# A mixture of experts whose weight chunks 0 to 4 are staged and copied by GpSimd

## The edit

Chunks 0 to 4 of an expert now land in five places of their own, and GpSimd copies each to the place where TensorE reads it, for every block anew. The loads of the next expert's chunks 0 to 4 wait for the last block's copies and no longer for TensorE's use. The bias row is issued behind chunk 4, where it was issued ahead of chunk 0. The scatter of the block before stands behind chunk 0 of the first products (behind chunk 3 in block 1); VectorE makes the pick tables and the gates of the slots at the head of the block, ahead of the activation, and waits for the bias row ahead of turning the gathered tokens. Tables and rows that lay where the new places are move to other buffers, and the final norm's row is loaded after expert 1. Chunks 0 to 4 of expert 0 are all among the early loads.

```diff
-        ST = sb("ST", [P, 64])
+        LAST_ROWS = sb("LAST_ROWS", [P, D])
+        ST = LAST_ROWS[:, 0:64]
...
+        STAGED = 5
         expert_weights = BIG[:, 0:12 * 2048].rearrange("p (c n) -> p c n", c=12)
+        staged = BIG[:, 12 * 2048:(12 + STAGED) * 2048].rearrange("p (c n) -> p c n", c=STAGED)
         chunk_landed = [ctx.enter_context(nc.semaphore(f"expert_chunk{c}_landed")) for c in range(12)]
 
         def load_expert_chunk(sp, e, c):
+            dst = staged[:, c, :] if c < STAGED else expert_weights[:, c, :]
             if c < 8:
-                src, dst = t["w1_2"].rearrange("e d f -> (e d) f")[bass.ds(e * D + c * P, P), :], expert_weights[:, c, :]
+                src = t["w1_2"].rearrange("e d f -> (e d) f")[bass.ds(e * D + c * P, P), :]
             else:
                 src = t["w2_2"].rearrange("e f d -> (e f) d")[bass.ds(e * D + (c - 8) * 2 * P, 2 * P), :].rearrange("(p j) n -> p (j n)", p=P)
-                dst = expert_weights[:, c, :]
             sp.dma_start(dst, src).then_inc(chunk_landed[c], 16)
 
         free_slot = (ws.first["w_out_2"] + 2) % SLOTS
-        early_chunks = [2 * free_slot, 2 * free_slot + 1, *range(6, 12)]
-
-        w_router = BIG[:, 12 * 2048:12 * 2048 + KT * 32].rearrange("p (k e) -> p k e", k=KT)
+        early_chunks = [*range(STAGED), *(c for c in range(STAGED, 12) if c >= 6 or c // 2 == free_slot)]
...
+                    def load_behind(last, e, row):
+
+                        for c in range(STAGED):
+                            sp.wait_ge(loop["chunk_copied"], last * STAGED + (c + 1))
+                            load_expert_chunk(sp, e, c)
+                        sp.wait_ge(loop["bias_used"], last + 1)
+                        load_bias1(sp, row)
+                        for c in range(STAGED, 12):
+                            sp.wait_ge(used, last * 12 + (c + 1))
+                            load_expert_chunk(sp, e, c)
 
                     sp.wait_ge(loop["first_blocks_ready"], 1)
                     last = sp.value_load(first_blocks[0:1, :], min_val=0, max_val=LAT // SLOT - 1)
-                    sp.wait_ge(loop["bias_used"], last + 1)
-                    load_bias1(sp, slice(1, 2))
-                    for c in range(12):
-                        sp.wait_ge(used, last * 12 + (c + 1))
-                        load_expert_chunk(sp, 1, c)
+                    load_behind(last, 1, slice(1, 2))
+                    sp.wait_ge(loop["bias2_scaled"], 1)
+                    sp.dma_start(norm_rows, t["final_norm_w_2"].partition_broadcast(P)).then_inc(S["late_loaded"].sem, 16)
                     sp.wait_ge(loop["plan_copied"], 1)
                     loads = sp.value_load(plan[4:5, 0:1], min_val=K, max_val=E)
                     with sp.Fori(2, loads) as i:
                         e = sp.value_load(plan[1:2, bass.ds(i, 1)], min_val=0, max_val=E - 1)
                         last = sp.value_load(plan[2:3, bass.ds(i, 1)], min_val=0, max_val=MAX_BLOCKS)
-                        sp.wait_ge(loop["bias_used"], last + 1)
-                        load_bias1(sp, bass.ds(e, 1))
-                        for c in range(12):
-                            sp.wait_ge(used, last * 12 + (c + 1))
-                            load_expert_chunk(sp, e, c)
+                        load_behind(last, e, bass.ds(e, 1))
...
+                @block.gpsimd
+                def _(pool):
+                    passed = SM[:, 704:704 + STAGED]
+
+                    def copy_staged(c):
+                        nc.gpsimd.tensor_copy(W[:, c, :], staged[:, c, :]).then_inc(loop["chunk_copied"], 1)
+
+                    pool.wait_ge(*done[7])
+                    for c in range(STAGED):
+                        pool.wait_ge(chunk_landed[c], 16)
+                        copy_staged(c)
+                    n = trips(pool)
+                    with pool.Fori(1, n) as i:
+                        load = pool.value_load(plan[0:1, bass.ds(i, 1)], min_val=0, max_val=E - 1)
+                        for c in range(STAGED):
+                            pool.wait_ge(chunk_landed[c], load * 16 + 16)
+                            pool.wait_ge(used, i * 12 + (c - 11))
+                            nc.gpsimd.tensor_tensor(passed[:, c:c + 1], ones[:, 0:1], ones[:, 0:1], ALU.add)
+                            copy_staged(c)
...
-                            pe.wait_ge(chunk_landed[c], load * 16 + 16)
+                            if c < STAGED:
+                                pe.wait_ge(loop["chunk_copied"], i * STAGED + (c + 1))
+                            else:
+                                pe.wait_ge(chunk_landed[c], load * 16 + 16)
...
+                    def products_and_scatter(i, load, behind=0):
+                        def scatter_between(c):
+                            if c == behind:
+                                scatter_last(i)
+
+                        first_products(i, load, beside=scatter_between)
...
-                    first_products(1, load)
-                    scatter_last(1)
+                    products_and_scatter(1, load, behind=3)
                     gather_next(1)
                     second_products(1, load)
 
                     load = pe.value_load(plan[0:1, 2:3], min_val=0, max_val=E - 1)
-                    first_products(2, load)
-                    pe.wait_ge(loop["bias2_scaled"], 1)
-                    for a in range(2):
-                        for g in range(4):
-                            ins = nc.tensor.matmul(PS[:, g, a * 256:a * 256 + 256], gates_by[0:E, a * P:(a + 1) * P], bias2[0:E, g * 256:g * 256 + 256],
-                                                   start=False, stop=False, skip_group_check=True)
-                    ins.then_inc(loop["bias2_added"], 1)
-                    pe.wait_ge(loop["bias2_added"], 1)
-                    scatter_last(2)
+                    add_second_bias()
+                    products_and_scatter(2, load)
                     gather_next(2)
                     second_products(2, load)
                     n = trips(pe)
                     with pe.Fori(3, n) as i:
                         load = pe.value_load(plan[0:1, bass.ds(i, 1)], min_val=0, max_val=E - 1)
-                        first_products(i, load)
-                        scatter_last(i)
+                        products_and_scatter(i, load)
...
-                    tables(lambda x: 10 + x)
-                    dve.wait_ge(*at("late_loaded", 32))
+                    dve.wait_ge(*at("late_loaded", 16))
                     nc.vector.tensor_tensor(bias2[0:E, :], bias2[0:E, :], gain_rows[0:E, :], ALU.mult).then_inc(loop["bias2_scaled"], 1)
                     n = trips(dve)
                     with dve.Fori(1, n) as i:
-                        activation(i)
                         load = load_of(i + 1)
+                        tables(lambda x: i * 10 + x)
+                        dve.wait_ge(loop["scattered"], i)
+                        gates_of_slots(0)
+                        spread_slots(i, 4)
+                        activation(i, 8)
+                        dve.wait_ge(bias_landed, load * 16 + 16)
                         turn_gathered(i + 1)
-                        dve.wait_ge(bias_landed, load * 16 + 16)
-                        gates_of_slots(0)
                         lay_bias()
-                        dve.wait_ge(loop["scattered"], i)
-                        spread_slots(i)
-                        tables(lambda x: i * 10 + (10 + x))
                         outputs(i)
```

More of the change, by code:

```diff
@@ L2052, in layers_and_experts_kernel @@
         window_layer(3, False)
+        STAGED = 5
         expert_weights = BIG[:, 0:12 * 2048].rearrange("p (c n) -> p c n", c=12)
+        staged = BIG[:, 12 * 2048:(12 + STAGED) * 2048].rearrange("p (c n) -> p c n", c=STAGED)
         chunk_landed = [ctx.enter_context(nc.semaphore(f"expert_chunk{c}_landed")) for c in range(12)]
         def load_expert_chunk(sp, e, c):
+            dst = staged[:, c, :] if c < STAGED else expert_weights[:, c, :]
             if c < 8:
-                src, dst = t["w1_2"].rearrange("e d f -> (e d) f")[bass.ds(e * D + c * P, P), :], expert_weights[:, c, :]
+                src = t["w1_2"].rearrange("e d f -> (e d) f")[bass.ds(e * D + c * P, P), :]
             else:
                 src = t["w2_2"].rearrange("e f d -> (e f) d")[bass.ds(e * D + (c - 8) * 2 * P, 2 * P), :].rearrange("(p j) n -> p (j n)", p=P)
-                dst = expert_weights[:, c, :]
             sp.dma_start(dst, src).then_inc(chunk_landed[c], 16)
         free_slot = (ws.first["w_out_2"] + 2) % SLOTS
-        early_chunks = [2 * free_slot, 2 * free_slot + 1, *range(6, 12)]
-        w_router = BIG[:, 12 * 2048:12 * 2048 + KT * 32].rearrange("p (k e) -> p k e", k=KT)
+        early_chunks = [*range(STAGED), *(c for c in range(STAGED, 12) if c >= 6 or c // 2 == free_slot)]
+        masks_at = consts_at["cos"][0]
+        w_router = CONST[:, masks_at:masks_at + KT * 32].rearrange("p (k e) -> p k e", k=KT)
```

(57 more changed lines are left out.)

## What the kernel has to compute

```python
logits = (xt @ w_router + b_router)
top_v, top_e = lax.top_k(logits, TOP_K)          # TOP_K = 4, 32 experts
gates = jax.nn.softmax(top_v, axis=-1)
...
def expert_block(args):
    xb, e = args
    return clamped_swiglu(xb @ w1[e] + b1[e]) @ w2[e] + b2[e]
...
y = jnp.zeros((T, D), h.dtype).at[row_tok].add(yb * row_gate[:, None])
```

## Where the time went without the edit

| what | value |
|---|---|
| time, median of 3 | 2311.32 us |
| profiled execution, its own time | 2313.27 us |
| its span | 2311.5 us |
| TensorE busy | 2186.8 us (95%) |
| VectorE busy | 1360.3 us (59%) |
| ScalarE busy | 622.2 us (27%) |
| GpSimd busy | 101.7 us (4%) |
| HBM read | 567.19 MB |
| granted TensorE clock, mean | 0.992 |

### One profiled run, no edit

How to read it: one execution, slowest core, us unless ns; L and a number is a source line. 1 busy time by engine, 2 the same in 40 slices (tenths; PEclk the granted TensorE clock), 3 DMA queues, 4 the chain that set the end, 5 groups by cost and what they waited for, 6 DMA issues and landing times. The chain is left out here.

```text
span 2311.5 us, 53432 instructions
## 1 busy us (share of the span) xinstructions
PE 2186.8 (95%) x22199; PEld 1398.5 (61%) x22200; DVE 1360.3 (59%) x2861; ACT 622.2 (27%) x1591; POOL 101.7 (4%) x234
## 2 busy tenths in 40 slices
PE   8999899999999999999999899899899889989987
PEld 3546685478744578777878656466456446645644
DVE  4989468453895663636745464555465555646455
ACT  3018442443221363336343311111111111111112
POOL 0001000000000051002001000000000000000000
PEclk9999999999999999999999999999999999999999
DMA  9670035301477103331240699989989998998997
GB/s 400 247 290 34 1 146 191 110 1 43 176 267 277 39 2 109 110 110 38 74 160 24 237 401 419 421 348 421 421 364 421 421 421 364 421 422 367 421 421 297
DMA packets 109778, 569.59 MB, mean 246 GB/s; under 512 B 11600, under 2 KB 13136, under 8 KB 50928
## 3 DMA queue, kind: packets, MB, share of 16 engines
q1 hardware_dynamic: 109680, 568.28, 61.4%
HBM read 567.19 MB, written 1.05 MB: 246 GB/s over the span
## 5 line engine op out<-in xcount | busy, mean ns | idle before, releaser
L3061 PE MATMUL PS<-BIG,PW 128*32 128x256 f32 x9216 | 527.2, 381 | 53.6 <-DMA BIG<-in_w 48.0
L3061 PEld LDWEIGHTS PS<-BIG,PW 128*32 128x32 f32 x9216 | 292.8, 110 | 286.0 <-DMA BIG<-in_w 102.7
L3097 PE MATMUL PS<-BIG,PW 128*32 128x256 f32 x4608 | 255.5, 379 | 0.0
L3310 DVE TENSOR_SCALAR PW<-PS 128x512 f32<-128x512 f32 x36 | 24.9, 692 | 337.9 <-PE PS L3061 337.9
L3097 PEld LDWEIGHTS PS<-BIG,PW 128*32 128x32 f32 x4608 | 149.6, 110 | 99.2 <-DVE PW L3319 0.4
L2921 ACT ACTIVATE PW<-PW 128x512 f32<-128x512 f32 x36 | 22.7, 630 | 672.3 <-DVE PW L3310 671.9
L386 DVE SCALAR_TENSOR_TENSOR BIG<-BIG,COND_ROWS 128x1024 f32<-128x1024 f32 x128 | 153.3, 1220 | 24.2 <-DMA BIG<-in_w_ada_columns 23.9
L1148 PE MATMUL PS<-HT,BIG 128*128 128x512 f32 (+1 forms) x448 | 152.0, 501 | 0.0
L2909 ACT ACTIVATE PW<-BIG,MOD,GAIN 128x64 f32<-128x64 f32 x296 | 102.2, 428 | 160.4 <-DVE BIG L3236 160.4
L1148 PEld LDWEIGHTS PS<-HT,BIG 128*128 128x128 f32 x448 | 85.1, 190 | 65.3 <-issue 60.3
L3325 DVE SCALAR_TENSOR_TENSOR HT<-HT,SM 128x1024 f32<-128x1024 f32 x72 | 91.6, 1273 | 45.9 <-DMA BIG<-in_b_rows 44.6
(11 more groups left out here) (544 smaller groups left out, 3185.8 us busy)
## 6 DMA issues: line engine op xcount, KB each, us to landing
BIG<-in_w SPq DMA_DIRECT2D x384, 1024.0 KB, 20.0
BIG<-in_l_w_ada_columns SPq DMA_DIRECT2D x40, 1024.0 KB, 7.2
BIG<-in_l_w_in SPq DMA_DIRECT2D x19, 2048.0 KB, 8.0
BIG<-in_w_ada_columns SPq DMA_DIRECT2D x24, 1024.0 KB, 7.0
BIG<-in_l_w_out SPq DMA_DIRECT2D x8, 2048.0 KB, 8.4
BIG<-in_w_in SPq DMA_DIRECT2D x7, 2048.0 KB, 7.9
BIG<-in_l_w_ada SPq DMA_DIRECT2D x4, 2048.0 KB, 18.2
BIG<-in_w_out SPq DMA_DIRECT2D x2, 2048.0 KB, 7.8
```

The lines of the kernel that those rows point to most:

```text
L3061: ins = nc.tensor.matmul(part_of(4 + half, g, u).rearrange("p (k x) -> p k x", x=64), xt[:, u, c, :], columns[:, :, g, :], start=False, st ...
L3097: ins = nc.tensor.matmul(part_of(7, g, u), at_[:, u, k, :], W[:, 8 + k // 2, k % 2 * D + g * 256:k % 2 * D + g * 256 + 256], start=(k == 0 ...
```

## On the chip

Change in run time: +2.5%.

The changed kernel takes 2369.77 us (median of 4 runs, 2367.13 to 2375.7), against 2312.45 us of the kernel before on the same chip: the ratio is 1.0251 (95% interval 1.0231 to 1.0272), 57 us slower.

The account below looks back on a forecast made before the run. The prediction took the kernel to be bound by its weight stream where the change acts. Its terms summed as 2311 + 32 (dips) + 7 (tail) - 5 (start) = 2345 us; it predicted 2343 us, range 2318 to 2362 us.

Parts of the forecast that it names:

- That the change is slower: Whole kernel: the bias row, queued behind five chunks, lands late; 2343 us predicted, chance 0.81 of slower.
- Block start at T+17 and end at T+43: Block waiting for its late bias row: starts at T+17, not near T+3, and ends near T+43, not T+33.
- The dips of the weight stream: Two-block experts: queue dry at T+42.5, chunk 5 issued at T+58; 15 us idle against 7.5, four times, +32 us.
- The start, 5 us given back: Start of the expert loop: the earlier start of expert 1 gives back about 5 us.
- the sum of 2345 us: Whole kernel: 2311 + 32 (dips) + 7 (tail) - 5 (earlier start of expert 1) = 2345 us.
- The tail, +7 us: From the last expert's weights landing to the outputs: grows from 36 us to 43, +7 us.
- Copies of 2 to 4 us, not needed before TensorE gets there: GpSimd's copies of staged chunks: estimated 2 to 4 us each, not needed before TensorE gets there.
- What staging could save: Queue dips: five staged places should hide 12.5 us of about 7.5 us idle; rival: 3 to 5 us saved each.
- the other side: Rival: the small bias transfer overtakes queued chunks, staging hides most of each dip, 2290 us; chance 0.13 of faster.

## Review

### Why the prediction was right in direction and short in size

**The main cause** of the 57 us is the place of the bias row in the queue. The changed kernel issues the next expert's 8 KB row behind its chunks 0 to 4. With GpSimd's copies cut to 32 of 2048 columns (0.2 us each; the products then use stale weights), moving the row back ahead of chunk 0 brings the time from 2368.7 to 2310.6 us, 58 us; moving the row alone in the kernel before costs 43.5 us (2358.1 us). The row then lands 12.5 us into its own expert, the block that needs it starts that late, its second block uses chunk 5 that late, and the queue stands idle meanwhile: four dips of 74 us together, against 33 in the kernel before.

**A second cost hides behind it.** GpSimd's copies hold up VectorE's activation. With the row ahead of chunk 0 they cost 32 us (2342.3 against 2310.6 us), and two steps of the activation take 76.5 us in 36 blocks with whole copies against 49.5 with small ones. With the row behind they cost 1 us by the medians (2369.8 against 2368.7) and some 5 by the ratios, which is not clear of the noise: what small copies take off TensorE's waits for the activation (78.0 to 40.2 us) comes back as waits behind the row (22.3 to 58.4 us). The two do not add up, and undoing only one of them gives back 28 us or 1 to 5 us.

**The copies cost that much only together with the new order of scatter and VectorE.** With the five places and whole copies alone in the kernel before (row ahead of chunk 0, scatter behind all the first products, VectorE's order as before) it took 2321.6 us, ratio 1.0038; the early scatter and VectorE's new order alone, without staging, took 2317.3 us, ratio 1.0019. Both together, with the row ahead, took 2342.3 us, ratio 1.0129. In the old order TensorE's second products wait 2.9 us in all for the activation, in the new one 69.5 us. Which of the two moves exposes the activation was not tried apart.

**That the change is slower:** right, and for the reason given. The prediction read VectorE's 14 waits of up to 3.7 us for a row ahead of chunk 0 as the sign that a small row does not overtake the chunks ahead of it; such waits alone do not show that. The changed kernel does: the row issued at 1684.8 us lands at 1708.0 us, right behind chunk 4, for which GpSimd waited until 1707.9 us, and there are 25 such waits, though of only up to 6.2 us, as the whole block had moved late with it.

**Block start at T+17 and end at T+43** (T is the landing of the expert before, five chunks of 2.49 us or 12.5 us ahead of the row's): right. The row at 1708.0 us makes T 1695.5; the first products began at T+16.2 and the block ended at T+43.7.

**The dips of the weight stream, one for each expert with two blocks, four times 15 us of idle queue instead of 7.5, +32 us:** mis-sized, by 9 us. The 40 slices of GB/s show 74 us against 33, 41 us more. The stream says the same from block 6 to the last expert. (T is reckoned as the row's landing less 12.5 us after, and before as the landing of chunk 7, eight chunks on, less 20 us.) T of block 6 was 1484.7 us before and 1499.9 after, 15.2 later; T of the last expert was 2262.9 and 2319.3, 56.4 later. So the stretch with the dips cost 41 us. The dip that was traced in steps of 5 us began near 1736.5 us, 1.5 us ahead of T+42.5, and the issue that ended it came at 1752.1 us, T+56.6 where T+58 was forecast. But the data set in 1 to 2 us after it, and GB/s stayed under 421 (356, 397, 369) in the next three windows of 5 us: 17.2 us without data and 1.7 us at a lower rate, 18.9 and not 15.

**The start, 5 us given back:** this step failed, and it is the largest miss, 20 us of the 30 between the sum of 2345 us and the profiled 2375.7 us. It is 15.2 us lost, measured at block 6. The prediction had thought of expert 1's earlier loads and left out that GpSimd copies expert 0's five chunks in one stretch, 9.30 us from 1314.04 us on, just while VectorE picks the experts. VectorE's timeline of the changed kernel, and then of the kernel before:

```profile
1319.67 3.81 DVE L3258 TENSOR_TENSOR CONST<-CONST,SM 128x128 f32<-128x128 f32 x2
```

```profile
1314.55 0.62 DVE L3221 TENSOR_TENSOR BIG<-CONST,SM 128x128 f32<-128x128 f32 x2
```

Two operations of 0.62 us took 3.81, and one ahead of them 1.18 and not 0.17 us. Block 0's first products began at 1332.55 and not 1323.20 us, 9.3 us late. Of these 4.1 us were there already when the output projection of the mixer ended, 2.7 of them because its first 80 products took 20.25 and not 17.50 us. That part is TensorE's clock and not the copies: the granted clock from 1281 to 1303 us was 0.84 against 1.00, and in the kernel before with only the row moved, which has no copies, it was 0.80 and the 80 products took 20.30 us. With copies of 32 columns, in whose run they took 17.50 us, T of block 6 came at 1488.4 us, 3.7 us behind the kernel before: 11.5 of the 15.2 us had gone, of which 3.4 us were there before the copies began. And the loads of expert 1, which were to start 5 us earlier, started at 1329.5 and not 1326.9 us and stopped after chunk 4 and the row, from 1332.8 to 1347.2 us, for the use of chunk 5 by the late block 0. Yet the copies at the start explain little of the 57 us: in the run with small copies the stretch with the dips cost 46 us and not 41, and of the 11.5 us gained at the start 4.8 were left at the end (spans of 2373.9 and 2369.1 us). Why the dips grew there is open.

**The tail, +7 us:** right. From the last expert's T to the end of the outputs' step (L3376 at 2363.35 us, L3339 at 2299.67 before) are 44.1 us against 36.8. The end of the kernel gave back 1.3 us. The sum of the three is 15.2 + 41.2 + 7.3 - 1.3 = 62.4 us, which is the difference of the two profiled spans.

**Copies of 2 to 4 us, not needed before TensorE gets there:** right of the copies in the changed kernel (1.94 us, and the copied chunks were ready), wrong as an account of what they cost, as it looked at TensorE's wait for the data and not at VectorE. The two activation steps of the changed kernel took 1.22 and 1.21 us on average instead of 0.68 and 0.69.

**What staging could save:** the prediction gave the other side 3 to 5 us for each dip. With staging alone in the kernel before, four dips went from 33 to 28 us and the kernel was 8 us slower (2321.6 us); there TensorE's first products did wait for the copies, 49.2 us in all, where they had waited 48.0 us for the weights themselves. Even without the row's move the staging would not have paid.

### What to carry to other kernels

Where a small transfer lands behind what was issued ahead of it, as the 8 KB row did here, its cost is set by what stands ahead of it: ask of each load when its reader needs it and not how large it is. Five more buffers for the large loads pushed the small one behind them out by just those five chunks, 12.5 us. And when two costs lie in parallel, undo both before any of them is called harmless: copies that cost 1 to 5 us behind a longer wait cost 32 us without it.

### What the runs showed of the hardware

A GpSimd copy and a VectorE operation with two inputs from SBUF hold each other up. VectorE's timeline beside GpSimd's in the changed kernel:

```profile
1838.62 0.69 DVE L3349 TENSOR_SCALAR PW<-PS 128x512 f32<-128x512 f32 x1 [0.17 <-PE PS L3091]
...
1839.17 1.89 POOL L2893 COPY BIG<-BIG 128x2048 f32<-128x2048 f32 x1
1839.22 2.38 DVE L3352 TENSOR_TENSOR PW<-PW 128x512 f32<-128x512 f32 x1
...
1841.64 0.69 DVE L3354 SCALAR_TENSOR_TENSOR PW<-PW 128x512 f32<-128x512 f32 x1
1841.66 2.42 POOL L2893 COPY BIG<-BIG 128x2048 f32<-128x2048 f32 x1
1842.37 0.71 DVE L3356 STREAM_TRANSPOSE PW<-PW 128x512 f32<-128x512 f32 x1
1843.13 8.80 PE L3143 MATMUL PS<-BIG,PW 128*32 128x256 f32 x128 [2.86 <-DVE PW L3356]
```

The multiply that starts 0.05 us behind the copy takes 2.38 us where 0.68 is usual, and ends 0.54 us after the copy. Where VectorE comes first, 0.02 us ahead, it takes its 0.69 us and the copy takes 2.42 instead of 1.89 us. The transposition beside the same copy, with one input, keeps its 0.71 us; but at 1724.11 us a one-input TENSOR_SCALAR of 2 columns, 0.16 us as a rule, took 1.86 us beside a copy, so the number of inputs is not all of it. The Trainium skill says of this, on the page SBUF — State Buffer, section "SBUF: two separate sides", that the port pair which GpSimd and VectorE share is an exclusive lock, which a VectorE operation with two SBUF inputs takes against a GpSimd operation that reads SBUF, or in a two-port mode, and that whichever starts first holds it for the whole instruction. For the two-input operations the trace agrees, in both directions (2.38 and 2.42 us); which mode the small one-input operation ran in no run here shows.

TensorE's granted clock fell in short stretches that the page's slices of 59 us do not show. From 1710 to 1715 us it was 0.66 on average, after TensorE had stood idle for 2.6 us at the block's start, and 32 first products took 3.31 us where they take 1.93; that is a part of the stretch at the lower of the two levels, 1.2 GHz. From 1843 to 1848 us it was 0.66 too, and the second products took 8.80 us where they take 7.11, after a wait of 2.86 us for the activation. But the same wait of 2.85 us at 1815.34 us left the products at 7.11 us, so the last idle time alone does not tell it: of the changed kernel's 35 blocks behind the first, eight had second products of 8.80 us, after waits of 2.4 to 4.1 us, and sixteen had 7.11 us after waits of 2.4 to 2.9 us. With copies of 32 columns, where that wait is at most 1.75 us, all took 7.11 us.
